# Three further matmuls behind each of the gathers 20 to 29 of a decoder layer's expert stage

### Which function is being tuned?

```python
def peer_ffn(h, w_q, sub_keys, u_tab, v_tab):
    ...
    def chunk(args):
        xc, ec, gc = args                                  # tokens, 128 experts of each, gates
        a = jnp.einsum('td,ted->te', xc, u_tab[ec])
        w = gc * jax.nn.gelu(a, approximate=False)
        return jnp.einsum('te,ted->td', w, v_tab[ec])
...
        r = DEEPNORM_ALPHA * h + peer_ffn(h, peer_w_q[i], peer_sub_keys[i], peer_u[i], peer_v[i])
        ple = jax.nn.sigmoid(r @ w_ple_gate[i] + b_ple_gate[i]) * (p[i] @ w_ple_proj[i])
        x = layer_norm(r + ple, ln2_g[i], ln2_b[i])
```

### Which lines change?

Behind the matmuls of each of the gathers 20 to 29 TensorE does three matmuls of the 128x128 identity with 256 columns of `h_rep` into bank 2, whose result nobody reads. They come after the signal that frees the slot, and before the matmuls of the next gather.

```diff
+WARM, WARM_FROM = 3, 20
...
+            def keep_warm():
+                nc.tensor.matmul(ps[2][:, 0:DQ], ident, m["h_rep"][:, 0:DQ], start=True, stop=True)
+
             for g in range(GATHERS):
                 pe.wait_ge(s["diag_ready"], g + 1)
                 if g >= GATHERS - LATE:
...
                                             m[f"uv{g % SLOTS}"][:, D + c * DQ:D + (c + 1) * DQ],
                                             start=(g == 0), stop=(g == GATHERS - 1))
                 last.then_inc(s["values_done"], 1)
+                if WARM_FROM <= g < GATHERS - LATE:
+                    for _ in range(WARM):
+                        keep_warm()
```

### What does the profiler show before the change?

How to read it: one execution, slowest core, us unless ns; L and a number is a source line. 1 busy time by engine, 2 the same in 40 slices (tenths; PEclk the granted TensorE clock), 3 DMA queues, 4 the chain that set the end, 5 groups by cost and what they waited for, 6 DMA issues and landing times.

```text
span 245.0 us, 3033 instructions; the slowest of 8 cores (242.9 to 245.0 us)
## 1 busy us (share of the span) xinstructions
PE 147.8 (60%) x1253; PEld 66.6 (27%) x1253; DVE 82.4 (34%) x250; ACT 41.0 (17%) x111; POOL 43.3 (18%) x47
## 2 busy tenths in 40 slices
PE   0799999999988955586561063323333333333693
PEld 0573448447545511333120010000000000000152
DVE  1003004000212210304809884444354454535504
ACT  2005004203253430102021310000000000000304
POOL 0000000000000000000074046443343242770000
PEclk9997999999999885568555555555555555555558
DMA  6999999999999999999999999999999999999970
GB/s 182 276 327 322 321 349 345 379 348 326 353 293 338 334 345 341 350 340 354 326 348 324 336 338 341 349 321 330 337 349 345 342 346 341 344 305 324 336 243 27
DMA packets 10565, 78.88 MB, mean 322 GB/s; under 512 B 1204, under 2 KB 1332, under 8 KB 3252
## 3 DMA queue, kind: packets, MB, share of 16 engines
q1 hardware_dynamic: 4616, 41.47, 50.4%
q0 software_dynamic: 5936, 37.23, 45.0%
HBM read 78.56 MB, written 0.13 MB: 321 GB/s over the span
## 4 chain that ended last, share of the span: by engine, by line
DMA 47%; PE 34%; DVE 7%; POOL 4%; issue 3%; SPq 2%; ACT 1%; POOLq 0%; DVEq 0%
DMA uv<-uv_dram,expert 22%; DMA pwq<-pwq_dram 13%; PE bank L350 12%; DMA w_ple_proj<-w_ple_proj_dram 9%; PE bank L363 8%; PE bank L377 4%; DMA head<-head_dram 3%; POOL uv L315 2%; SPq L286 2%; PE bank L547 2%; PE bank L368 2%; PE bank L383 1%; PE bank L430 1%; PE bank L438 1%; DVE uv L877 1%
## 5 line engine op out<-in xcount | busy, mean ns | idle before, releaser
L547 PE MATMUL bank<-uv,w_diag 128*32 128x256 f32 x256 | 34.6, 634 | 66.9 <-DVE w_diag L869 66.9
L315 POOL DMA_INDIRECT uv<-uv_dram,expert x30 | 33.6, 1120 | 170.9 <-DVE expert L843 121.8
L877 DVE SCALAR_TENSOR_TENSOR uv<-uv,h_rep 128x1024 f32<-128x1024 f32 x32 | 39.1, 1225 | 43.8 <-DMA uv<-uv_dram,expert 42.4
L547 PEld LDWEIGHTS bank<-uv,w_diag 128*32 128x32 f32 x256 | 6.5, 141 | 95.0 <-DVE w_diag L869 95.0
L676 ACT ACTIVATE act_gelu<-act 128x1 f32<-128x1 f32 x32 | 6.5, 203 | 82.4 <-DVE uv L877 82.4
L363 PE MATMUL bank<-pwq,hT 128*32 128x256 f32 x128 | 13.1, 566 | 5.1 <-DMA pwq<-pwq_dram 5.1
L350 PE MATMUL bank<-w_k,head 128*128 128x512 f32 x32 | 15.7, 654 | 0.0
L377 PE MATMUL bank<-head 128*128 128x288 f32 x32 | 10.0, 479 | 7.8 <-DMA head<-head_dram 7.8
L350 PE MATMUL bank<-w_v,head 128*128 128x512 f32 x32 | 13.9, 593 | 0.0
L377 PEld LDWEIGHTS bank<-head 128*128 128x128 f32 x32 | 7.2, 230 | 10.0 <-DMA head<-head_dram 7.8
L869 DVE TENSOR_SCALAR w_diag<-consts,act_gelu,gates 128x32 f32<-128x32 f32 x32 | 9.5, 297 | 0.1
(11 more groups left out here) (210 smaller groups left out, 160.0 us busy)
## 6 DMA issues: line engine op xcount, KB each, us to landing
w_gate<-w_gate_dram SPq DMA_DIRECT2D x2, 4096.0 KB, 40.7
pwq<-pwq_dram SPq DMA_DIRECT2D x8, 1024.0 KB, 28.0
w_br<-w_br_dram SPq DMA_DIRECT2D x2, 2048.0 KB, 23.6
w_out<-w_out_dram SPq DMA_DIRECT2D x4, 1024.0 KB, 20.9
w_ple_gate<-w_ple_gate_dram POOLq DMA_DIRECT2D x5, 512.0 KB, 19.6
head<-head_dram SPq DMA_DIRECT2D x2, 1088.0 KB, 8.8
w_k<-w_k_dram SPq DMA_DIRECT2D x2, 1024.0 KB, 14.8
w_q<-w_q_dram SPq DMA_DIRECT2D x1, 2048.0 KB, 22.5
```

The source lines that it names most:

```text
L315: pool.indirect_dma_start(out=dst, out_offset=None, in_=table, in_offset=bass.IndirectOffsetOnAxis(ap=index, axis=0)).then_inc(arrived, 16)
L547: last = nc.tensor.matmul(tile(7, c, 0, DQ), m["w_diag"][:, g % WE, :], m[f"uv{g % SLOTS}"][:, D + c * DQ:D + (c + 1) * DQ], start=(g == 0 ...
L877: nc.vector.scalar_tensor_tensor(out=u, in0=u, scalar=1.0, in1=m["h_rep"][:], op0=ALU.mult, op1=ALU.mult, accum_out=m["act"][:, g:g + 1]). ...
```

### How fast was the old version?

| | before |
|---|---|
| time, median of 3 (lowest to highest) | 247.11 us (246.75 to 247.54) |
| the profiled execution: its own time / its span | 247.09 us / 245.0 us |
| spans of the 8 cores | 242.9 to 245.0 us |
| mean granted TensorE clock of the cores | 0.698 to 0.736 of full speed |
| TensorE busy | 147.8 us (60%) |
| VectorE, ScalarE, GpSimd busy | 82.4, 41.0, 43.3 us |
| moved by DMA | 78.88 MB, mean 322 GB/s |

### What was predicted before the run?

The prediction took memory traffic, through the last w_ple_proj transfer, to bound the kernel. From 247.1 us it removed at most 0.15 us, counted as 0.0, and added 0, giving 247.1 us, range 246.4 to 248.0.

### Did it help?

The kernel needs nearly the same time, 0.45% more.

The changed kernel took 248.23 us (247.68 to 248.96) against 247.11 us (246.75 to 248.18): the ratio is 1.0045, 95% interval 1.0031 to 1.0060. It is slower by about 1.1 us, above the stated range of 246.4 to 248.0 us.

A forecast was written before the change was run, and what follows sets the result against it.

The forecast's parts named there:

- The bound: At the kernel's end: memory traffic sets it, the last w_ple_proj piece taking 21.64 us from 218.08 us.
- The lag and the clock in the gathers: Gathers 20 to 29: TensorE falls behind about 0.5 us per gather at 1.2 GHz, then the clock rises and it catches up.
- the estimate: In the gathers at 2.4 GHz: TensorE needs about 1.8 us of the 3.18 us per gather.
- No transfer starved: In the gathers: late issue starves no transfer, since a piece issued 21 us ahead tolerates it.
- The gain in the w_ple_gate product: Behind the gathers: the warm clock shortens the w_ple_gate matmuls from 5.99 to about 3.4 us, 2.6 us on TensorE.
- it only waits longer ... added 0: Before the last w_ple_proj piece: TensorE's saved time becomes waiting; at most 0.15 us leaves the path, 0 is added.
- The added term: On the path to the kernel's end: time the change adds, put at 0 us.
- The slower rival named in the prediction: Gathers 20 to 29: clock stays 1.2 GHz, r about 6 us late, about 250.5 us; chance of slower overall 0.13.

### Why was the prediction wrong?

**The cause.** The kernel is slower because TensorE's granted clock is at 1.2 GHz behind the landing of the last transfer, of w_ple_proj, where it was up before. On the slowest core the time from the last w_ple_proj piece's landing to the end of the last VectorE instruction grew from 3.15 to 3.95 us, 0.80 of the 1.1 us by which the span grew; the rest is mostly a landing 0.24 us later, which is within what cores of one execution differ by (over eight cores the median landing is 238.8 us before and 238.9 after). The last stretch, from VectorE's product for the second half of the columns to the end of its last instruction, took 2.57 to 2.59 us on seven of the eight cores before and 3.18 or 3.19 us on seven of the eight after. The stretches of the two traces show how it comes: in the 4 us ahead of that tail TensorE was busy 3.85 us before and 2.25 us after, and the granted clock in the 3 us behind was 1.00 before and 0.50 after.

**The bound was right.** The prediction said that the last transfer of w_ple_proj sets the end. In both traces the chain runs through it, 21.64 us before and 22.01 us after.

**The lag and the clock in the gathers were right in kind.** The prediction had TensorE fall behind in the gathers, the clock rise by that, and the lag worked off. Three added matmuls were put at 2.6 to 3.2 us at the low clock and took 2.93. The clock rose within the first gathers (0.53 in 202 to 206 us, 0.81 in the next four), and TensorE had caught up by 211.91 us. A gather with the clock up took 2.6 us of TensorE (0.74 and 1.86), not 1.8: the estimate halved everything, and the trace shows 0.81 on that core and 1.56 us for the three matmuls even on a core at 1.00. The prediction took the 0.81 in the kernel before for an average over a rise; in half microseconds it is 0.81 all the way from 237.0 to 239.5 us, a level that was held, and the changed kernel's slowest core had no more in its gathers 20 to 29. A gather still fitted into the 3.18 us that it takes, so the miss cost nothing. No transfer starved, as far as the times can tell: with 66 such matmuls behind the gathers 0 to 21 the ratio to the kernel before was 1.0016, as for the unchanged kernel on that chip (1.0017).

**The gain in the w_ple_gate product was right in kind.** The prediction put it at 5.99 to 3.4 us; it measured 4.9 us busy on the slowest core, at 0.81. As predicted it won nothing, it turned into waiting: 1.22 us for the last piece.

**The failed step: "it only waits longer ... added 0".** So the prediction judged the TensorE time saved in the w_ple_gate product. It counted the wait as free and took everything behind the last landing over from the kernel before at its old speed. But that tail holds matmuls on the path, and in the kernel before they ran behind 5.99 us of unbroken work: the granted clock was 0.50 until 236.5 us, 0.81 from 237.0 us on, and 1.00 from 240.0 us. In the changed kernel the product ended earlier and was broken by waits; the clock was still 0.81 when its last piece was multiplied and 0.50 from 240.0 us on. The added term was 0.8 us, not 0. The Trainium skill, in "TensorE: Matmul & The Clock Gate", section "HAM oscillation — how this bites in real kernels", describes a case of this kind: bursts of matmuls between waits for transfers, where the clock is taken back in the wait and the next burst starts cold. The traces agree in kind: on core 2 of the changed kernel eight records of the product took 0.64 us, and the next eight, behind a wait of 1.69 us, 1.08 us; on the slowest core the piece behind the wait of 1.22 us was still multiplied at 0.81, and the clock fell later.

**The evidence beyond the two traces.** On a second chip, where the unchanged kernel took 252.12 us, the changed one took 253.41 us, and its last stretch was long (3.10 to 3.19 us) on six of eight cores. With three more unread matmuls in the waits for the last w_ple_gate pieces it took 252.66 us, and that stretch was short again (2.57 to 2.59 us) on six of eight cores and 2.73 us on a seventh. The two were run in different series, with ratios to the kernel before of 1.0074 (1.0046 to 1.0101) and 1.0029 (1.0010 to 1.0049), so it is the traces that prove this step and not the times alone. With no added matmuls but six of the eight pieces of the product left out, so that TensorE waits 4.62 us, the clock of the slowest core stayed at 0.50 and the stretch was long on six of eight cores; its time, 252.53 us, is too near the unchanged kernel's to prove the cost by itself. With the same thirty matmuls behind the gathers 12 to 21 the product ran slowly again (4.84 and 0.64 us around one wait of 0.80), the stretch was at most 2.66 us on six cores, and the kernel took 252.58 us.

**The slower rival named in the prediction did not come.** It had the clock stay at 1.2 GHz in the gathers and r, the input of the w_ple_gate product, about 6 us late. VectorE began to form r at 230.62 us on the slowest core, 0.6 us earlier than before.

**Left open.** Which waits let the clock fall in time for the tail is not shown. In the kernel before, core 3 too waited 0.83 us for its last w_ple_gate piece, and was granted 1.00 from 236 to 240 us and had a short end (2.57 us). Whether the filled kernel keeps a small cost (1.0029 against 1.0017) could not be told within the intervals. That the changed kernel costs more on the second chip (253.41 against 252.12 us) fits its trace, where the low clock begins before the last w_ple_gate piece and slows the w_ple_proj matmuls too (2.35 us in one piece), but that size was argued from one trace and not isolated.

### What carries over to other kernels?

Where the end is set by a transfer, look at what the path does behind the landing and at which clock: here the same two records took 0.38 or 0.58 us, by what TensorE had done just ahead. Raising the clock early won nothing here, as TensorE then outran its data; unread matmuls, if any, were of use in the last waits ahead of the tail, and the most that they can win is the difference between the tail's matmul times at the two clocks. A stage that gets faster and then waits need not be free when that engine has work on the path later.

### What did the runs show of the hardware that was not expected?

- With the clock up, cores 0, 1, 4 and 5 of the changed kernel were granted 0.81 and cores 2, 3, 6 and 7 1.00 over whole stretches, and the durations follow: the eight records of a gather took 0.74 us at 0.81, 0.64 us at 1.00 and 1.08 us at 0.50.
- Matmuls of one column depend on the clock too: two records of the averaging matmul took 0.38 us at 1.00 and 0.58 us at 0.50, four records 0.58 and 0.99 us. From the second half's product to the end of VectorE's last instruction that was 0.6 us (2.58 against 3.18).
- On core 7 of the changed kernel the clock was back for the tail (0.59 in 236 to 240 us, 1.00 from 241 us), and the stretch from the second half's product on took 2.58 us. All four w_ple_proj pieces were multiplied there in one go of 2.21 us from 237.79 us; on core 2 they were too, 2.38 us from 237.17 us, and the clock was 0.50 to the end, so that alone does not explain it.
- One and the same kernel, as two series of executions on one chip, differed by 0.17% (interval 0 to 0.34%).
